# The up projection's weight parts moved by one 64-byte line in SBUF

## The chip, the cores and the metric

The kernel runs on one core of one Trainium2 chip. The metric is device time in microseconds for one execution; it is given as the median of several runs.

## The reference

Three layers work in turn on 512 tokens of width 1024, all in float32: a retention layer, a latent-attention layer, and a third block with pooling, neighbourhood attention and an MLP. The change touches the MLP's up projection alone:

```python
h = rmsnorm(x, norm_mlp_g[l])                                   # (512, 1024)
x = x + jnp.square(jax.nn.relu(h @ w_up[l])) @ w_down[l]        # w_up (1024, 4096), w_down (4096, 1024)
return rmsnorm(x, final_g)
```

## The kernel before

Every matrix product is made of three matmuls. A float32 operand is split into a high part in the format that TensorE takes (`hi`, a copy on ScalarE) and the remainder (`lo = x - hi`, a subtraction on VectorE or GpSimd); then hi by hi, hi by lo and lo by hi are added up in PSUM. `split_dots` (lines 614 to 616) issues them: its first operand is the stationary one, its second the moving one. A row of the profile such as `bank<-xhi,whi` names the moving operand first and the stationary one second.

The large products are done with seven block products in place of eight, on blocks and sums of blocks. In the up projection (`up_product`) the weights are stationary, 128 columns at a time, and the tokens are moving, 256 at a time. It runs over 16 iterations `i` of 128 hidden rows by two; in each there are seven products `f`, each with 4 blocks of the contraction and three matmuls per block. The moving operand of product 0, 1, 4 and 6 is a part of `xhi`/`xlo`, that of 2 and 5 is `dr_hi`/`dr_lo`, that of 3 is `s2u_hi`/`s2u_lo`; the sums behind `dr` and `s2u` are made by VectorE (`hid`) at the opening of the stage.

The weights of iteration i come in two sets, n = 2i and 2i + 1, and go round three places, n % 3. SyncE loads a set into its stage buffer, VectorE adds sums of blocks to it, ScalarE makes the high part (`up_hi`), VectorE the remainder (`up_lo`; for set 1 and half of set 2 GpSimd does it, line 929). `up_set(n)` says which buffers these are: for n % 3 = 0 they are `stage3`, `whi_a`, `wlo_a`; for the others `stage[p % 2]` with `whi[..]`, `wlo[..]`. The down projection that follows (`seven`, with the stage called DN) goes on with the same three places through `seven_stage` and `seven_parts`. There the weights are moving, 512 columns at a time, and parts of the hidden rows are stationary.

The order of the work is written out by hand for each engine, and semaphores hold it together: a set is used when `d_tlo` has counted its remainders, and its buffers are free when `u_m` has counted its products.

Buffers of SBUF stand one after the other in the order in which they are declared, and a scope that ends gives its room back. In bytes of one partition: `stage0` begins at 0, `stage1` at 9216, `whi0` at 18432, `whi1` at 27648, `wlo0` at 36864, `wlo1` at 46080, `whi_a` at 55296, `wlo_a` at 63488, `xhi` at 71680, `xlo` at 88064; `s_hi2` shares its place with `xhi`'s start. All of these are multiples of 128, so they start at the first byte of an even line of 64 bytes. Further on stand small tensors of 56, 192, 32, 128 and 16 bytes, 424 in all, which is six lines and 40 bytes; so what comes after them starts 40 bytes into a line. Some of these scopes begin with a gap of one line (`gap("gap_dr", 1, h)`). With the gaps, `c_hi`, `dr_hi`, `dr_lo`, `s2u_hi`, `s2u_lo`, `v_hi`, `s_hi`, `npt_hi`, `pt_hi`, `vb_hi` and `stage3` start in an odd line, and `hid` and `nv_hi` in an even one, each 40 bytes in.

Of the kernel before, what the change touches and what calls it, by code (L numbers as in the profile page):

```python
# [9 lines left out]
F32R = mybir.dt.float32r  # L10
# [5 lines left out]
P = 128  # L16
# [36 lines left out]

PANEL = 2304
PAN = 2048
QK_REST = 320
PAN_R = (KX - 1) * QK_REST
A0 = 0
# [77 lines left out]
def program(nc, t, out):  # L136
    with ExitStack() as ctx:
        def sb(name, shape, dt=F32, where=ctx):
            return where.enter_context(nc.sbuf_tensor(name, shape, dt))

        def gap(name, lines, where=ctx):
            if lines:
                sb(name, [P, 16 * lines], F32, where)
# [6 lines left out]

        stage = [sb(f"stage{i}", [P, PANEL]) for i in range(2)]
        whi = [sb(f"whi{i}", [P, PANEL], F32R) for i in range(2)]
        wlo = [sb(f"wlo{i}", [P, PANEL], F32R) for i in range(2)]
        edge = stage[1][:, PAN:PAN + 8 * PAD].rearrange("p (a n) -> p a n", a=4)
        with ExitStack() as h:
            whi_a = sb("whi_a", [P, PAN], F32R, h)
            wlo_a = sb("wlo_a", [P, PAN], F32R, h)
        with ExitStack() as h:
# [8 lines left out]
        with ExitStack() as h:  # L167
            s_hi2 = sb("s_hi2", [P, PK, HALF], F32R, h)
            s_lo2 = sb("s_lo2", [P, PK, HALF], F32R, h)
            comb = sb("comb", [P, KF // 2, HALF], F32, h)  # L170
            stage2 = sb("stage2", [P, PAN], F32, h)
        xhi = sb("xhi", [P, KX, SEQ], F32R)
# [39 lines left out]
        with ExitStack() as h:  # L212
# [11 lines left out]
            with ExitStack() as g:  # L224
                c_tok = sb("c_tok", [P, TT, KVLORA], F32, g)
                q_tok = sb("q_tok", [P, TT, QLORA], F32, g)
                k_tok = sb("k_tok", [P, TT, P], F32, g)
                wkr = sb("wkr", [P, QK_REST], F32, g)
                wkr_hi = sb("wkr_hi", [P, QK_REST], F32R, g)
                wkr_lo = sb("wkr_lo", [P, QK_REST], F32R, g)  # L230
            with ExitStack() as g:
# [59 lines left out]
        with ExitStack() as h:  # L291
# [7 lines left out]
            dr_lo = sb("dr_lo", [P, 2, PK, HALF], F32R, h)  # L299
            stage3 = sb("stage3", [P, PAN], F32, h)  # L300
            s2u_hi = sb("s2u_hi", [P, PK, HALF], F32R, h)
# [202 lines left out]
        def own_panel(st):  # L504

            return B0 if st is AO else L0 if st is BO else END

        def up_set(n):

            p = WO + 1 + n % 3  # L510
            return (stage3, whi_a, wlo_a) if n % 3 == 0 else (stage[p % 2], *parts(p))

        def seven_stage(st, d):

            if st is DN:
                return up_set(d + 2)[0]
            i = own_panel(st) % 2
            return (stage[i], stage[1 - i], stage2)[d % 3]

        def seven_parts(st, d):  # L520

            if st is DN:
                hi, lo = up_set(d + 2)[1:]
            else:
                hi, lo = ((whi[0], wlo[0]), (whi[1], wlo[1]), (whi_a, wlo_a))[d % 3]
            return hi[:, 0:PAN], lo[:, 0:PAN]

# [53 lines left out]
        def parts(p):  # L581

            if p in APART:
                return whi_a, wlo_a
            i = (p + sum(p > b for b in APART)) % 2
            return whi[i], wlo[i]
# [25 lines left out]
        def split_dots(pe, dst, a_hi, a_lo, b_hi, b_lo, start, stop, onto=False):  # L612

            pe.matmul(dst, a_hi, b_hi, start=start, stop=False, skip_group_check=onto)  # L614
            pe.matmul(dst, a_hi, b_lo, start=False, stop=False, skip_group_check=onto)  # L615
            return pe.matmul(dst, a_lo, b_hi, start=False, stop=stop, skip_group_check=onto)  # L616
# [5 lines left out]
        def _(sp):  # L622
# [42 lines left out]
            def seven_load(st, d):  # L665

                f, g = divmod(d, st.dq)
                if d >= 3:
                    sp.wait_ge(d_tlo, 2 * (st.at + d - 2))
                if g == 0 and SUMMED[f] is not None:  # L670
                    sp.wait_ge(t_sum, 16 * st.ready[SUMMED[f]])
                sp.dma_start(seven_stage(st, d)[:, 0:PAN], seven_panel(st, f, g)).then_inc(d_ld[(st.at + d) % 3], 16)
# [78 lines left out]
            def up_load(n):  # L751

                i = n // 2
                if n == 0:
                    sp.wait_ge(e_oc, 2 * NS)
                    sp.wait_ge(l_blo, HN // 2)
                elif n < 3:
                    sp.wait_ge(w_lo, 2 * (WO + 2 + n))
                else:
                    sp.wait_ge(d_tlo, 2 * (UA + n - 2))  # L760
                to = up_set(n)[0]
                c, c2 = slice(512 * (i % 4), 512 * (i % 4) + 512), slice(1024 * (i % 2), 1024 * (i % 2) + 1024)
                if n % 2 == 0:
                    sp.dma_start(to[:, 0:512], t["usum"][0, i // 4, :, c]).then_inc(d_ld[(UA + n) % 3], 16)
                    sp.dma_start(to[:, 512:1536], t["w"][UP + 8 + i // 2, :, c2]).then_inc(d_ld[(UA + n) % 3], 16)
                else:
                    sp.dma_start(to[:, 0:512], t["w"][UP + 4 + i // 4, :, c]).then_inc(d_ld[(UA + n) % 3], 16)
                    sp.dma_start(to[:, 512:1024], t["usum"][1, i // 4, :, c]).then_inc(d_ld[(UA + n) % 3], 16)
# [17 lines left out]
        def _(pool):  # L786
# [34 lines left out]
            def weights_lo(st, d):  # L821

                hi, lo = seven_parts(st, d)
                for b in range(2):
                    r = slice(b * PAN // 2, (b + 1) * PAN // 2)
                    pool.wait_ge(d_thi, 2 * (st.at + d) + b + 1)
                    pool.tensor_tensor(lo[:, r], seven_stage(st, d)[:, r], hi[:, r].bitcast(F32), ALU.subtract
                                       ).then_inc(d_tlo, 1)
# [111 lines left out]
        def _(pe):  # L940
# [95 lines left out]
            def seven(st, d, blocks, dst=None, c0=0, c1=512, start=False):  # L1036

                s_hi, s_lo = operand_parts(st, d)
                wh, wl = [w.rearrange("p (k n) -> p k n", k=PK) for w in seven_parts(st, d)]
                f, g = divmod(d, st.dq)  # L1040
                pe.wait_ge(d_slo, st.op + d + 1)
                for kk in range(PK):
                    if kk % 2 == 0:
                        pe.wait_ge(d_tlo, 2 * (st.at + d) + kk // 2 + 1)
                    for a in blocks:
                        r = slice(a * P, (a + 1) * P)
                        to = bank[st.banks[f][a]][:, c0:c1] if dst is None else dst
                        last = split_dots(pe, to, s_hi[:, kk, r], s_lo[:, kk, r], wh[:, kk, c0:c1], wl[:, kk, c0:c1],
                                          (start or g == 0 and f != 4) and kk == 0, g == st.dq - 1 and kk == PK - 1,
                                          f == 4)  # L1050
                return last
# [173 lines left out]
            for q in range(TT):  # L1225
                pe.wait_ge(b_clo, q + 1)
                r = slice(q * P, (q + 1) * P)
                for k in range(KX):
                    if q == 0 and k in (0, 3):
                        pe.wait_ge(w_lo, 2 * (M0 - 1) + 1 + (k > 0))  # L1230
                    if q == 0 and k == KX - 1:
                        pe.wait_ge(b_wl, 8 * HA + 1)
                    wh, wl = ([w[:, k * QK_REST:(k + 1) * QK_REST] for w in parts(M0 - 1)] if k < KX - 1 else
                              [wkr_hi[:, :], wkr_lo[:, :]])
                    last = split_dots(pe, E[q][:, 0:QK_REST], xhi[:, k, r], xlo[:, k, r], wh, wl, k == 0, k == KX - 1)
                last.then_inc(b_ql, 1)
# [373 lines left out]
        def _(act):  # L1610
# [21 lines left out]
            def weights_hi(st, d):  # L1632

                act.wait_ge(d_ld[(st.at + d) % 3], loads(st.at + d))
                for b in range(2):
                    r = slice(b * PAN // 2, (b + 1) * PAN // 2)
                    copy(seven_parts(st, d)[0][:, r], seven_stage(st, d)[:, r], d_thi)
# [1681 lines left out]
```

## Time and profile before

| | us |
|---|---|
| median of 3 runs | 1385.6 |
| lowest, highest | 1385.48, 1385.89 |
| the profiled execution, from its first to its last instruction (its span) | 1385.1 |
| TensorE busy in it | 1367.3 |
| VectorE busy | 1008.2 |
| ScalarE busy | 745.7 |
| GpSimd busy | 305.8 |

Of the profiled execution no other time than its span is given; the median of the runs is 0.5 us above it. Busy times are unions of an engine's instructions. Successive matmuls overlap in the profile, since their ends include the way through the array; so the step from start to start, not the duration, tells how fast a sequence of them goes.

### The profile page before, as it was taken

To read this page: it belongs to the slowest core of one execution; us is meant where nothing else is said; L and a number is where in the kernel's file an instruction comes from. 1 tells how busy PE (TensorE), PEld (TensorE's weight loads), DVE (VectorE), ACT (ScalarE), POOL (GpSimd) and SP (SyncE) were. 2 spreads that over 40 slices of the span, in tenths; PEclk is the share of its full clock that TensorE was granted. 3 is DMA by queue.
4 is the path that set the end of the run, shared out by engine and by line. 5 is a ranking of instruction groups with operands and counts; after the bars stand their busy time and mean duration, and the time that the engine had idled before them with its cause. 6 is when DMAs were issued, how large, how long until landed. Compare 5 with 4: busy or idle time off the path is not lost.

```text
span 1385.1 us, 19133 instructions
## 1 busy us (share of the span) xinstructions
PE 1367.3 (99%) x7308; PEld 1182.2 (85%) x7308; DVE 1008.2 (73%) x1671; ACT 745.7 (54%) x1197; POOL 305.8 (22%) x161
## 2 busy tenths in 40 slices
PE   8999999999999999999999999999999999999998
PEld 7788888888888888888888888778888999998887
DVE  7979687889933755554555479936868887889895
ACT  5453535466544443344334446648956556576554
POOL 2050414110134444333433310025213000000000
PEclk9999999999999999999999999999999999999999
DMA  7458575475367988965796556354122675455552
GB/s 268 165 177 232 196 203 174 141 280 203 135 191 216 320 206 236 279 185 150 227 280 183 164 213 260 140 191 127 53 85 76 176 210 151 144 180 213 191 192 103
DMA packets 53898, 260.37 MB, mean 188 GB/s; under 512 B 5568, under 2 KB 10304, under 8 KB 28224
## 3 DMA queue, kind: packets, MB, share of 16 engines
q1 hardware_dynamic: 37152, 163.04, 33.6%
q0 software_dynamic: 5760, 41.95, 15.4%
q10 hardware_dynamic: 10912, 54.40, 10.9%
q8 instruction: 46, 0.75, 0.2%
q14 instruction: 28, 0.23, 0.0%
HBM read 252.03 MB, written 91.23 MB: 248 GB/s over the span
## 4 chain that ended last, share of the span: by engine, by line
PE 80%; DVE 13%; DMA 3%; ACT 2%; issue 1%; SPq 0%; POOL 0%; DVEq 0%; ACTq 0%; POOLq 0%
PE bank L614 21%; PE bank L616 21%; PE bank L615 21%; PE bank L1336 6%; PE bank L1398 3%; PE bank L1287 3%; DVE wlo L2291 3%; PE bank L1315 1%; DVE wlo_a L2291 1%; DMA v_spill<-v_tok 1%; DMA cols<-in_cols 1%; DMA stage<-in_w 1%; DMA stage<-tsum 1%; DVE ar_lo L2291 1%; DVE xres L2469 1%
## 5 line engine op out<-in xcount | busy, mean ns | idle before, releaser
L793 POOL TENSOR_TENSOR wlo<-stage,whi 128x1024 fp32r<-128x1024 f32 (+2 forms) x68 | 169.1, 2512 | 436.6 <-ACT whi L1618 350.3
L1621 ACT ACTIVATE whi<-stage 128x1024 fp32r<-128x1024 f32 (+2 forms) x155 | 148.2, 1002 | 111.1 <-PE bank L616 92.3
L2291 DVE TENSOR_TENSOR wlo<-stage,whi 128x1024 fp32r<-128x1024 f32 (+1 forms) x133 | 152.8, 1177 | 13.9 <-ACT whi L1621 13.8
L614 PE MATMUL bank<-xhi,whi 128*128 128x256 f32 (+1 forms) x300 | 98.6, 329 | 1.6 <-POOL wlo L929 1.2
L616 PE MATMUL bank<-xhi,wlo 128*128 128x256 f32 (+1 forms) x300 | 98.5, 328 | 0.0
L615 PE MATMUL bank<-xlo,whi 128*128 128x256 f32 (+1 forms) x300 | 98.5, 328 | 0.0
L1618 ACT ACTIVATE whi<-stage 128x1024 fp32r<-128x1024 f32 (+2 forms) x74 | 76.1, 1079 | 19.7 <-issue 14.6
L2291 DVE TENSOR_TENSOR wlo_a<-stage,whi_a 128x1024 fp32r<-128x1024 f32 (+1 forms) x60 | 71.6, 1217 | 15.2 <-ACT whi_a L1621 15.2
L614 PE MATMUL bank<-whi,xhi 128*128 128x512 f32 (+1 forms) x204 | 78.3, 384 | 2.1 <-DVE wlo L2291 1.2
L616 PE MATMUL bank<-whi,xlo 128*128 128x512 f32 (+1 forms) x204 | 77.3, 379 | 0.0
L615 PE MATMUL bank<-wlo,xhi 128*128 128x512 f32 (+1 forms) x204 | 77.2, 378 | 0.0
L1621 ACT ACTIVATE whi_a<-stage 128x1024 fp32r<-128x1024 f32 (+1 forms) x56 | 53.8, 1009 | 21.2 <-PE bank L616 14.0
L614 PEld LDWEIGHTS bank<-xhi,whi 128*128 128x128 f32 x300 | 57.0, 190 | 7.0 <-DVE hid L2501 1.4
L615 PEld LDWEIGHTS bank<-xlo,whi 128*128 128x128 f32 x300 | 57.0, 190 | 5.0
L616 PEld LDWEIGHTS bank<-xhi,wlo 128*128 128x128 f32 x300 | 57.0, 190 | 4.9
L1621 ACT ACTIVATE whi<-oT 128x1024 fp32r<-128x1024 f32 x34 | 34.1, 1052 | 38.1 <-DVE oT L2752 17.9
L842 POOL TENSOR_TENSOR wlo<-stage,whi 128x1024 fp32r<-128x1024 f32 x12 | 30.2, 2532 | 107.0 <-ACT whi L1621 107.0
L2291 DVE TENSOR_TENSOR pt_lo<-bank,pt_hi 128x384 fp32r<-128x384 f32 (+1 forms) x48 | 26.6, 595 | 35.4 <-ACT pt_hi L1621 35.4
L1336 PE MATMUL bank<-xhi,whi 128*128 128x512 f32 x128 | 50.7, 396 | 0.0
L1336 PE MATMUL bank<-xhi,wlo 128*128 128x512 f32 x128 | 50.0, 391 | 0.0
L1336 PE MATMUL bank<-xlo,whi 128*128 128x512 f32 x128 | 49.9, 390 | 0.0
L614 PE MATMUL bank<-ql_hi,whi 128*128 128x512 f32 x120 | 46.9, 391 | 0.0
(499 smaller groups left out, 4332.8 us busy)
## 6 DMA issues: line engine op xcount, KB each, us to landing
stage<-in_w SPq DMA_DIRECT2D x71, 1024.0 KB, 5.0
tsum<-in_w ACTq DMA_DIRECT2D x32, 1024.0 KB, 12.2
stage<-tsum SPq DMA_DIRECT2D x32, 1024.0 KB, 4.8
tsum<-in_w POOLq DMA_DIRECT2D x16, 1024.0 KB, 10.0
tsum<-tsum POOLq DMA_DIRECT2D x16, 1024.0 KB, 9.9
stage<-in_w SPq DMA_DIRECT2D x8, 1152.0 KB, 6.9
usum<-in_w POOLq DMA_DIRECT2D x8, 1024.0 KB, 10.0
stage<-usum SPq DMA_DIRECT2D x32, 256.0 KB, 3.9
```

The source lines that it names most:

```text
L614: pe.matmul(dst, a_hi, b_hi, start=start, stop=False, skip_group_check=onto)
L615: pe.matmul(dst, a_hi, b_lo, start=False, stop=False, skip_group_check=onto)
L616: return pe.matmul(dst, a_lo, b_hi, start=False, stop=stop, skip_group_check=onto)
L793: pool.tensor_tensor(lo[:, r], stage[p % 2][:, r], hi[:, r].bitcast(F32), ALU.subtract).then_inc(w_lo, 1)
L842: pool.tensor_tensor(lo[:, r], a_staged(h, j)[:, r], hi[:, r].bitcast(F32), ALU.subtract).then_inc(g_plo, 1)
L1287: last = pe.matmul(bank[4 + q][:, 0:w], left, right, start=i == 0, stop=i == 4)
L1315: last = pe.transpose(dst[min(kt, 2)][:, at:at + P], prob[:, src:src + P], ident[:, :])
L1336: last = pe.matmul(bank[0][:, :], left[:, k, f], right[:, k, :], start=i == 0, stop=i == 23)
L1398: last = pe.matmul(bank[m][:, :], left[:, k, m * P:(m + 1) * P], right[:, k, :], start=i == 0, stop=i == 23)
L1618: act.activation(parts(p)[0][:, r], stage[p % 2][:, r], ACT.Copy).then_inc(w_hi, 1)
L1621: act.activation(dst, src, ACT.Copy, scale=scale).then_inc(signal, 1)
L2291: dve.tensor_tensor(dst, src, hi.bitcast(F32), ALU.subtract).then_inc(signal, 1)
```

## The change

The up projection reads its weight parts from places that are 64 bytes (`LINE` = 16 float32 elements) off the old ones. For two of the three sets they start 16 columns further into the same buffers, which are wide enough (2304 columns for 2048). For the third set there are two new tensors, `whi_u` and `wlo_u`, that begin one line below `whi_a` and `wlo_a`, at 55232 and 63424; their first lines are the last of `wlo1` and of `whi_a`. The old `up_set` lives on as `third_set` for the down projection, which keeps its places. Staged weights, moving operands, instructions, loads and waits stay as they were.

```diff
+LINE = 16
...
-        wlo = [sb(f"wlo{i}", [P, PANEL], F32R) for i in range(2)]
+        wlo = [sb("wlo0", [P, PANEL], F32R)]
+        with ExitStack() as h:
+            gap("gap_u", PANEL // 16 - 1, h)
+            whi_u = sb("whi_u", [P, PAN], F32R, h)
+            wlo_u = sb("wlo_u", [P, PAN], F32R, h)
+        wlo.append(sb("wlo1", [P, PANEL], F32R))
...
-        def up_set(n):
+        def third_set(n):
 
             p = WO + 1 + n % 3
             return (stage3, whi_a, wlo_a) if n % 3 == 0 else (stage[p % 2], *parts(p))
 
+        def up_set(n):
+
+            x, hi, lo = third_set(n)
+            return (x, whi_u, wlo_u) if n % 3 == 0 else (x, hi[:, LINE:], lo[:, LINE:])
+
         def seven_stage(st, d):
 
             if st is DN:
-                return up_set(d + 2)[0]
+                return third_set(d + 2)[0]
...
             if st is DN:
-                hi, lo = up_set(d + 2)[1:]
+                hi, lo = third_set(d + 2)[1:]
```

## Rows read from the trace of the kernel before

**Rows 1.** The page: busy us, share, instructions; granted clock; last chain by engine.

```profile
PE 1367.3 (99%) x7308; PEld 1182.2 (85%) x7308; DVE 1008.2 (73%) x1671; ACT 745.7 (54%) x1197; POOL 305.8 (22%) x161
...
PEclk9999999999999999999999999999999999999999
...
PE 80%; DVE 13%; DMA 3%; ACT 2%; issue 1%; SPq 0%; POOL 0%; DVEq 0%; ACTq 0%; POOLq 0%
```

**Rows 2.** Windows: stretch, length, busy us of each engine, clock, DMA share, GB/s.

```profile
1061.00:1075.00 14.00, 12.01 (x97) 11.29 (x96) 13.57 (x18) 10.15 (x15) 4.91 (x3) 1.00 0.26 70
...
1075.00:1227.00 152.00, 152.00 (x1269) 152.00 (x1268) 122.18 (x197) 91.69 (x138) 3.32 (x4) 1.00 0.59 167
```

**Rows 3.** Timeline of TensorE, up projection: start us, us, instruction.

```profile
1062.12 0.36 PE L614 MATMUL bank<-xhi,whi_a 128*128 128x256 f32 x1
...
1101.74 0.28 PE L614 MATMUL bank<-xhi,whi 128*128 128x256 f32 x1
...
1107.50 0.28 PE L614 MATMUL bank<-dr_hi,whi 128*128 128x256 f32 x1
...
1108.94 0.28 PE L614 MATMUL bank<-s2u_hi,whi 128*128 128x256 f32 x1
...
1110.38 0.28 PE L614 MATMUL bank<-dr_hi,whi 128*128 128x256 f32 x1
...
1111.82 0.28 PE L614 MATMUL bank<-xhi,whi_a 128*128 128x256 f32 x1
...
1227.02 0.40 PE L614 MATMUL bank<-whi,dr_hi 128*128 128x512 f32 x1
```

**Rows 4.** Groups by form, 1061 to 1227.1 us: count, busy us, mean ns.

```profile
L614 PE MATMUL bank<-xhi,whi 128*128 128x256 f32 x172 | 48.8, 284 | 1.6 <-POOL wlo L929 1.2 <-DVE xlo L2291 0.4
...
L614 PE MATMUL bank<-xhi,whi_a 128*128 128x256 f32 x84 | 23.9, 284 | 0.0
```

**Rows 5.** Timeline of TensorE, second layer, weights moving, latent rows stationary.

```profile
460.02 0.28 PE L615 MATMUL bank<-wlo,c_hi 128*128 128x256 f32 x1
...
461.94 0.28 PE L616 MATMUL bank<-whi,c_lo 128*128 128x256 f32 x1
```

**Rows 6.** Timeline of TensorE, down projection.

```profile
1234.53 0.39 PE L614 MATMUL bank<-whi_a,dr_hi 128*128 128x512 f32 x1
...
1237.93 0.39 PE L614 MATMUL bank<-whi,s_hi 128*128 128x512 f32 x1
...
1243.37 0.39 PE L614 MATMUL bank<-whi,dr_hi 128*128 128x512 f32 x1
```

**Rows 7.** Timeline of TensorE, first layer.

```profile
73.12 0.39 PE L614 MATMUL bank<-v_hi,s_hi 128*128 128x512 f32 x1
...
76.97 0.39 PE L616 MATMUL bank<-v_hi,s_lo 128*128 128x512 f32 x1
```

**Rows 8.** Timeline of TensorE, neighbourhood attention, six matmuls and the next.

```profile
966.73 0.28 PE L614 MATMUL bank<-npt_hi,nv_hi 128*128 128x256 f32 x1
...
967.41 0.29 PE L1464 MATMUL bank<-nz 128*128 128x256 f32 x1
```

**Rows 9.** Groups by form, whole run, attention of the second layer.

```profile
L614 PE MATMUL bank<-pt_hi,vb_hi 128*128 128x256 f32 x16 | 4.6, 290 | 0.0
...
L615 PE MATMUL bank<-pt_lo,vb_hi 128*128 128x256 f32 x16 | 4.5, 283 | 0.0
```

**Rows 10.** Groups of VectorE by form, 1055 to 1385 us.

```profile
L2291 DVE TENSOR_TENSOR wlo<-stage,whi 128x1024 fp32r<-128x1024 f32 x67 | 80.1, 1218 | 11.4 <-ACT whi L1621 11.4
L2291 DVE TENSOR_TENSOR wlo_a<-stage,whi_a 128x1024 fp32r<-128x1024 f32 x33 | 39.6, 1220 | 6.7 <-ACT whi_a L1621 6.7
L2291 DVE TENSOR_TENSOR dr_lo<-hid,dr_hi 128x1024 fp32r<-128x1024 f32 x13 | 15.9, 1223 | 11.7 <-ACT dr_hi L1621 11.7
```

**Rows 11.** Opening of the up projection: GpSimd's timeline, waits of 1060 to 1076 us.

```profile
1064.75 3.06 POOL L929 TENSOR_TENSOR wlo<-stage,whi 128x1024 fp32r<-128x1024 f32 x1 [1.90 <-ACT whi L1621]
...
PE bank L614 <- POOL wlo L929: 1.2, 1, 1.2
...
PE bank L614 <- DVE xlo L2291: 0.4, 1, 0.4
```

## The prediction

> **What bounds the kernel now.** I read the page first. TensorE is busy for 1367.3 of 1385.1 us, the chain that ended last stands on it for 80%, and its granted clock is at the top in every slice, which is the 2.4 GHz level [rows 1]. So a change pays only by what it does to TensorE's matmuls or to a wait in front of them. The busy share says nothing of that by itself, because matmuls overlap in the profile; what counts is the step from one start to the next.
>
> Second, the busy time by stretches, for the up projection alone. From 1075 to 1227 us TensorE is busy 152.00 of 152.00 us, VectorE 122.18, ScalarE 91.69 and GpSimd 3.32; in the opening, 1061 to 1075 us, TensorE is idle for 14.00 - 12.01 = 2.0 us [rows 2]. In the body of the stage TensorE is the only limit. In the opening others decide.
>
> Third, the timeline of TensorE in that body, matmul by matmul. One iteration takes seven products of twelve matmuls each (4 blocks of the contraction, three hi/lo combinations). Four products stream `xhi`/`xlo`, two stream `dr_hi`/`dr_lo`, one streams `s2u_hi`/`s2u_lo`, and all have the weight parts as stationary operand. From 1101.74 to 1107.50 us there are 48 starts of x products: 5.76 us / 48 = 120.0 ns. From 1107.50 to 1108.94 twelve of dr: 1.44 / 12 = 120.0 ns. To 1110.38 twelve of s2u: 120.0 ns. To 1111.82 twelve of dr again: 120.0 ns [rows 3]. The stage has 16 x 7 x 12 = 1344 such matmuls, 16 x 4 x 12 = 768 of them on x (the rows of the first combination count 172 + 84 = 256, times 3 combinations [rows 4]) and 576 on dr and s2u. 1344 x 0.120 = 161.3 us is what the change can touch.
>
> **The change, part by part.** It removes and adds no instruction, no transfer and no wait. It moves operands: in the stage's 64 hi copies on ScalarE the output, in the 61 remainders on VectorE and 3 on GpSimd the output and one input, and in the 1344 weight loads the source. All move by 64 bytes. `stage`, the loads into it, `x`, `dr` and `s2u` stay where they are, and so does the down projection, which keeps the old places.
>
> TensorE. Count lines of 64 bytes by the order of allocation. Before, every weight part starts on an even line, at its first byte; so does x. `dr` and `s2u` start 40 bytes into an odd line, since five small tensors of 424 bytes stand ahead of them and a gap of one line. After, the weight parts start on an odd line. So before, x shares the parity of the weights and dr and s2u do not; after, x does not and dr and s2u do. If parity cost anything, the rows of x and of dr would differ now. They are both 120.0 ns [rows 3].
>
> The pairs that arise are also seen elsewhere. Moving on an even line with stationary on an odd one, at 256 columns, is the product with `c_hi`: 16 steps from 460.02 to 461.94 us, 1.92 / 16 = 120.0 ns [rows 5]. At 512 columns, moving even and stationary odd (`whi_a` on `dr_hi`) takes (1237.93 - 1234.53) / 15 = 226.7 ns, and both even (`whi` on `s_hi`, the third operand set) (1243.37 - 1237.93) / 24 = 226.7 ns [rows 6]. Both odd (`v_hi` on `s_hi` of the first layer) takes (76.97 - 73.12) / 17 = 226.5 ns [rows 7]. The three agree within what two decimals of a start can tell. So I take nothing for the 1344 matmuls: the bound from rows 3 and 5 is a few hundredths of a ns each, below 0.1 us in all.
>
> Both ends outside that: there are short runs of 256 columns that go at another pace. The values product of the third layer (`npt` on an odd line, `nv` on an even one, both 40 bytes in) goes at (967.41 - 966.73) / 6 = 113.3 ns [rows 8], 6.7 ns less. The attention product of the second layer (`pt` and `vb`, both on odd lines) has one combination that lasts 290 ns where the other lasts 283 [rows 9], 7 ns more. Those are the prices of the rivals below. I don't take them, because the first runs in two pieces of 128 columns and in sixes, the second follows a matmul of 384 columns in threes, and neither is the unbroken stream of the up projection, to which rows 3 and 5 are nearest.
>
> VectorE, ScalarE, GpSimd. The remainder of 1024 columns takes 1218 ns on VectorE where all three operands are on even lines, 1220 ns where the staged input is on an odd line (`stage3`), 1223 ns for `dr_lo` with hi and lo on odd lines [rows 10]. The mean differs by 5 ns at most, so 61 x 5 ns = 0.3 us, and it lies behind TensorE: VectorE has 152 - 122 = 30 us of room in the body [rows 2]. If that cover were gone, 0.3 us would be the price. ScalarE has 152 - 92 = 60 us of room for the 64 copies.
>
> The opening. Here a wait ends on a moved instruction: GpSimd's remainder of the third set starts at 1064.75, takes 3.06 us in that row, and TensorE waits 1.2 us for it; later it waits 0.4 us for VectorE's `xlo`, which is not moved [rows 11]. The first wait is partly given back by the second. If the GpSimd instruction changed by as little as VectorE's (5 in 1218, 0.4%), it would be 0.01 us; I take nothing and allow 0.2 us either way.
>
> Sum: 0 on the span of 1385.1 us. The median of the runs shown is 1385.6, 0.5 us above that span; no change leaves it there. I forecast 1385.6 us, and 1385.0 to 1386.2 for this case (0.1 + 0.3 + 0.2 us).
>
> **The rivals.**
>
> Faster: part of the 120 ns is a clash of the two reads, and x is freed of it. 256 columns at 2.4 GHz are 106.7 ns, so 13.3 ns of each step are something else. At 512 columns the rest is the same, 226.7 - 213.3 = 13.3 ns. Should it be the weight load and the stream meeting in the same lines, the 768 matmuls on x would then stand as `npt` and `nv` stand: one line apart in parity and at the same byte in it. At 113.3 ns they save 768 x 6.7 = 5.1 us: 1380.5 us. For it: rows 8, the only pair with just that relation, and the fastest run of 256 columns in the rows. Against: dr, s2u and `c_hi` are on the other parity already and pay 120.0 all the same [rows 3, 5]. It decides (over 2.8 us, 0.2%, about what a measurement of this kernel can tell from no change) from 3.6 ns per matmul on x.
>
> The Trainium skill (TensorE: Matmul & The Clock Gate, section Back-to-back issue gap) gives N / 2.4 + 2.5 ns for the isolated gap at the high clock, 109.2 ns for 256 columns. The trace doesn't agree, with 120.0 ns; were the whole 10.8 ns a matter of lines and gone for x, that would be an estimate by that page of 8.3 us, 1377.3 us.
>
> Slower: dr and s2u now meet the weights in odd lines. Place: the 576 matmuls of three of the seven products. Price: 7 ns, as `pt` on `vb` in rows 9, 576 x 7 = 4.0 us: 1389.6 us. It decides from 2.8 / 576 = 4.9 ns each. Against it stands that x is on the weights' own parity now and pays nothing more [rows 3], and that both odd at 512 columns costs nothing [rows 7].
>
> Were both true at once, -5.1 + 4.0 = -1.1 us is no change again.
>
> The edit doesn't do what it says. That can be: the line of 64 bytes may be no unit of this memory at all. Then the time is that of the forecast, and it shares its chance.
>
> **How the numbers follow.** No change 0.78: every sustained run, of all pairs, goes at one pace. Faster by the first rival 0.13, for the one pair of rows 8 that fits. Slower by the second 0.09. Time: 1385.6. The range needs 8 in 10; the first case alone holds 0.78 in 1385.0 to 1386.2, so I reach a little towards both others, to paces of 3.4 ns less on x (768 x 3.4 = 2.6 us) and of 3.3 ns more on dr and s2u (576 x 3.3 = 1.9 us): 1383.0 to 1387.5. Faster 0.13, same 0.78, slower 0.09.
>
> **What would show it.** In the changed kernel's timeline of TensorE, 48 starts of x products in the body should again take 5.76 us, and twelve of dr or s2u 1.44 us. If x takes 5.4 us, the first rival holds; if dr takes 1.5 us, the second. VectorE's remainders should stay within 1210 to 1230 ns, and the step from the stage's first matmul to the first of the down projection within 0.3 us of 164.9 us (1062.12 to 1227.02 [rows 3]). The prediction is wrong if the pace depends on a relation that none of the pairs in the rows has: the new weights start at the first byte of an odd line, and no operand in rows 3 to 9 does.

## The result and the profile after

The changed kernel takes 1378.46 us (median of four runs, 1377.80 to 1380.29) where the kernel before takes 1385.54 us beside it (four runs, 1385.07 to 1385.89). The ratio is 0.995, with a 95% interval of 0.9936 to 0.9964: faster by 7.1 us, or 0.5%. The forecast of no change was wrong, and the time lies below its range.

The page of the changed kernel, with the same lines as [rows 1]:

```profile
PE 1361.3 (99%) x7308; PEld 1175.3 (85%) x7308; DVE 1011.2 (73%) x1671; ACT 745.4 (54%) x1197; POOL 306.3 (22%) x161
...
PEclk9999999999999999999999999999999999999999
...
PE 82%; DVE 11%; DMA 2%; ACT 2%; issue 1%; SPq 0%; POOL 0%; DVEq 0%; ACTq 0%; POOLq 0%
```

TensorE is still what the run stands on, the same 7308 matmuls, at the same granted clock of 2.4 GHz. It is 6.0 us less busy. The span is 1376.3 us, and the profiled run took 1378.31 us.

The timeline of TensorE through the up projection answers to [rows 3]. Line numbers are 11 higher in this kernel, and the third set is now called `whi_u`:

```profile
1060.36 0.36 PE L625 MATMUL bank<-xhi,whi_u 128*128 128x256 f32 x1
...
1083.44 0.28 PE L627 MATMUL bank<-xhi,wlo_u 128*128 128x256 f32 x1
1083.78 0.36 PE L625 MATMUL bank<-xhi,whi 128*128 128x256 f32 x1
...
1089.51 0.28 PE L625 MATMUL bank<-xhi,whi 128*128 128x256 f32 x1
...
1095.16 0.28 PE L625 MATMUL bank<-dr_hi,whi_u 128*128 128x256 f32 x1
...
1099.40 0.28 PE L625 MATMUL bank<-xhi,whi 128*128 128x256 f32 x1
...
1103.37 0.28 PE L627 MATMUL bank<-xhi,wlo 128*128 128x256 f32 x1
1103.91 0.39 PE L625 MATMUL bank<-xhi,whi 128*128 128x256 f32 x1 [0.27 <-DVE eight L3156]
...
1105.39 0.28 PE L625 MATMUL bank<-dr_hi,whi 128*128 128x256 f32 x1
...
1106.75 0.28 PE L625 MATMUL bank<-s2u_hi,whi 128*128 128x256 f32 x1
...
1108.11 0.28 PE L625 MATMUL bank<-dr_hi,whi 128*128 128x256 f32 x1
...
1109.47 0.28 PE L625 MATMUL bank<-xhi,whi_u 128*128 128x256 f32 x1
...
1114.91 0.28 PE L625 MATMUL bank<-dr_hi,whi 128*128 128x256 f32 x1
...
1218.27 0.40 PE L625 MATMUL bank<-whi,dr_hi 128*128 128x512 f32 x1
```

Read it as steps. The stage takes 1218.27 - 1060.36 = 157.91 us, where it took 164.91 [rows 3]: 7.0 us less, which is the difference of the medians. From 1109.47 the 48 starts of x take 5.44 us, 113.3 ns each, and the twelve of dr, s2u and dr before them 1.36 us each, 113.3 ns too: all seven products went faster, not those on x alone. But from 1089.51 to 1095.16 the 48 of x take 5.65 us, 117.7 ns each, and the 36 of dr, s2u and dr from there to 1099.40 take 4.24 us, 117.8. The pace changes at 1099.40, where x on `whi` follows dr on `whi_u` with no stall between them: the 35 steps from there to 1103.37 take 3.97 us, 113.4 ns each, and behind the short stall at 1103.37 it is 113.3 to the end of the stage. It had changed the other way, from 113.3 to 117.8, at the long step at 1083.44 (0.34 us).

The stage also starts 1.76 us earlier than before, but that is no gain of the change: 1.4 us of it arise between 854 and 912 us, and against the traces of six other whole kernels below (one of them with before's up projection as it was) before's trace has the same 1.3 to 1.4 us more there. From the down projection to the end both take the same, 1376.3 - 1218.27 = 158.0 us and 1385.1 - 1227.02 = 158.1.

The windows, as in [rows 2]:

```profile
1060.30:1073.30 13.00, 10.92 (x89) 10.32 (x88) 12.67 (x17) 9.64 (x13) 3.84 (x2) 1.00 0.25 72
1073.30:1218.30 145.00, 144.67 (x1269) 144.31 (x1269) 121.94 (x197) 91.56 (x138) 3.32 (x4) 1.00 0.63 176
```

The same 1269 matmuls of the body take 145 us instead of 152. VectorE has the same 122 us to do in them, so its room has shrunk from 30 us to 23. The waits of TensorE in the stage and the groups of VectorE by form:

```profile
PE bank L625 <- POOL wlo L940: 1.2, 1, 1.2
PE bank L1007 <- DVE h_tok L2487: 0.5, 1, 0.5
PE bank L625 <- DVE xlo L2302: 0.4, 1, 0.4
PE bank L625 <- DVE eight L3156: 0.3, 1, 0.3
```

```profile
L2302 DVE TENSOR_TENSOR wlo<-stage,whi 128x1024 fp32r<-128x1024 f32 x67 | 80.2, 1220 | 8.2 <-ACT whi L1632 8.2
...
L2302 DVE TENSOR_TENSOR wlo_u<-stage,whi_u 128x1024 fp32r<-128x1024 f32 x15 | 17.9, 1222 | 4.6 <-ACT whi_u L1632 4.4
```

GpSimd's 1.2 us and `xlo`'s 0.4 us are as in [rows 11], and the remainders take 1220 and 1222 ns as in [rows 10]. New is a wait for VectorE's `eight`, the work on the accumulators that TensorE now reaches too early.

That wait counts for more than its 0.3 us. The matmul behind it starts 1103.91 - 1060.36 = 43.55 us after the first of the stage; the same one of the kernel before, without such a wait, starts 1106.06 - 1062.12 = 43.94 us after it:

```profile
1106.06 0.28 PE L614 MATMUL bank<-xhi,whi 128*128 128x256 f32 x1
```

So the first quarter of the stage (336 of 1344 matmuls) gains only 0.4 us, and 6.6 of the 7.0 us come behind the wait: 1218.27 - 1103.91 = 114.36 us, where it took 1227.02 - 1106.06 = 120.96.

### The profile page after: what moved, and what is told of

It reads as the page before. It is cut to its first block, busy times and chain, and to the rows that moved or that the text cites. A ratio compares the mean times of both kernels' runs of the same rounds, so it can differ in the third digit from the quotient of the medians.

```text
span 1376.3 us, 19133 instructions
## 1 busy us (share of the span) xinstructions
PE 1361.3 (99%) x7308; PEld 1175.3 (85%) x7308; DVE 1011.2 (73%) x1671; ACT 745.4 (54%) x1197; POOL 306.3 (22%) x161
## 4 chain that ended last, share of the span: by engine, by line
PE 82%; DVE 11%; DMA 2%; ACT 2%; issue 1%; SPq 0%; POOL 0%; DVEq 0%; ACTq 0%; POOLq 0%
PE bank L625 22%; PE bank L627 22%; PE bank L626 22%; PE bank L1347 6%; PE bank L1409 3%; PE bank L1298 3%; DVE wlo L2302 2%; PE bank L1326 1%; DMA stage<-in_w 1%; DMA v_spill<-v_tok 1%; DVE wlo_a L2302 1%; DMA cols<-in_cols 1%; DVE ar_lo L2302 1%; DVE xres L2480 1%; PE bank L1489 1%
## 5 line engine op out<-in xcount | busy, mean ns | idle before, releaser
L626 PE MATMUL bank<-ql_lo,whi 128*128 128x512 f32 x120 | 46.7, 390 | 0.0
L627 PE MATMUL bank<-ql_hi,wlo 128*128 128x512 f32 x120 | 46.7, 390 | 0.0
```

## The experiments

**Place**, below, is how many bytes past a multiple of 256 an operand starts, counted by the order of allocation. In the kernel before, the weight parts and x stand at place 0, dr and s2u at 232. In the changed kernel two sets of weight parts stand at 64, the third at 192. Steps are from start to start on TensorE, in the steady stretches of the up projection.

**Which part of the change does it?** Four kernels, side by side with the kernel before (1385.77 us, 27 runs).

Two lines instead of one:

```diff
-LINE = 16
+LINE = 32
-            gap("gap_u", PANEL // 16 - 1, h)
+            gap("gap_u", PANEL // 16 - 2, h)
```

> All weight parts of the up projection moved by two lines (128 bytes) instead of one, so they start on even lines again. If the parity of the line decides (theory A: weight loads that start in an odd line go faster), the pace is back at 120.0 ns and the time at 1385.5 us. If any start off the old 512-byte grid does (theory B), the pace is 113 to 114 ns and the time about 1378.5 us.

1384.19 us, ratio 0.9983 (0.9972 to 0.9995); every operand on every set goes at about 118.7 ns, and the stage takes 164.32 us. Some 1.5 us of that (an estimate, 16 x (213.3 - 118.7) ns) are no matter of places. In this profile TensorE, less than a microsecond after it went on from its waits in the opening, has the lower clock of 1.2 GHz for 3.4 us, in which the steps are 213.3 ns; the eighth column is the granted clock:

```profile
1066.90:1070.40 3.50, 3.50 (x19) 3.50 (x18) 3.50 (x5) 3.34 (x4) 0.00 (x0) 0.51 0.00 0
```

The profiles of the third kernel of these four and of the one at 48 bytes below have the same stretch, the others don't. The pace is neither 120.0 nor 113.3: parity of the line is not what counts, and moving by 128 bytes isn't nothing either.

Only the two sets, the third at its old place:

```diff
-            return (x, whi_u, wlo_u) if n % 3 == 0 else (x, hi[:, LINE:], lo[:, LINE:])
+            return (x, hi, lo) if n % 3 == 0 else (x, hi[:, LINE:], lo[:, LINE:])
```

> Only the two sets in whi/wlo are moved by a line, the third (whi_a, wlo_a) stays on even lines. If each weight load's own place decides (A or B), matmuls on whi go at 113 to 114 ns and those on whi_a at 120.0; a third of the sets' matmuls are old, so the gain is about two thirds of 7.0 us: 1380.8 us. If the change only tips the whole stream into another rhythm that then holds (theory C), both kinds go at one pace, 113 to 114 or 120.

1383.74 us, 0.9984 (0.9973 to 0.9996). The timeline of TensorE:

```profile
1105.60 0.28 PE L625 MATMUL bank<-dr_hi,whi 128*128 128x256 f32 x1
...
1107.01 0.28 PE L625 MATMUL bank<-s2u_hi,whi 128*128 128x256 f32 x1
...
1109.84 0.28 PE L625 MATMUL bank<-xhi,whi_a 128*128 128x256 f32 x1
...
1114.15 0.28 PE L625 MATMUL bank<-xhi,whi 128*128 128x256 f32 x1
```

dr on a moved set: (1107.01 - 1105.60) / 12 = 117.5 ns (117.8 over many such). x on the unmoved set: (1114.15 - 1109.84) / 36 = 119.7 (120.0 over many). The pace goes with the set, and 113.3 comes up only for eight steps of x in the opening.

The changed kernel with dr, s2u (and `stage3` between them) 64 bytes lower, at 168:

```diff
-            gap("gap_dr", 1, h)
+            gap("gap_dr", 0, h)
```

> The changed kernel with dr, s2u and stage3 one line lower, so that dr and s2u are on even lines and the weights on odd ones. If the place of the weights alone decides (A, B), the up projection stays at 113 to 114 ns on all operands, about 1378.5 us. If the relation of stream and load decides (theory R), products on dr and s2u change their pace and those on x don't. The down projection, whose stationary operand moves with dr, is 226.7 ns if stationary parity is nothing there.

1383.10 us, 0.9979 (0.9968 to 0.9991); x on the two sets 113.3 ns; on the third 117.8 where it follows dr, and 113.3 where it follows x on the two sets; dr and s2u 118 to 120. So dr and s2u, which hadn't moved in the change, lose its gain by moving. The down projection, which also uses them, went from 152.38 to 153.31 us up to the last matmul.

The same edit to the kernel before, with the weight parts untouched:

> The kernel before with dr, s2u and stage3 one line lower: weights on even lines, dr and s2u on even ones as well. If the place of the weights alone decides (A, B), the up projection stays at 120.0 ns throughout, about 1385.5 us. If the relation decides (R), products on dr and s2u leave 120.0 and those on x don't.

1383.59 us, 0.9984 (0.9973 to 0.9995). Its timeline:

```profile
1106.43 0.29 PE L614 MATMUL bank<-dr_hi,whi 128*128 128x256 f32 x1
...
1107.81 0.28 PE L614 MATMUL bank<-s2u_hi,whi 128*128 128x256 f32 x1
...
1109.17 0.28 PE L614 MATMUL bank<-dr_hi,whi 128*128 128x256 f32 x1
...
1110.53 0.28 PE L614 MATMUL bank<-xhi,whi_a 128*128 128x256 f32 x1
...
1114.83 0.28 PE L614 MATMUL bank<-xhi,whi 128*128 128x256 f32 x1
```

s2u and dr take 1.36 us for twelve, 113.3 ns; x takes 4.30 us for 36, 119.4 (120.0 from its second product on). The stage takes 162.43 us, 2.5 less than before: about a third of its gain is had with the weights where they were, and the down projection takes back 0.9 us as in the kernel above. It is the relation of stream and weights that counts.

**Is there a simple rule for the distance?** Four other distances, one run each beside one of before (1385.47 us); the third set moves down by as much as the others move up.

```diff
-LINE = 16
+LINE = 8    # the others: 12, 20, 24
-            gap("gap_u", PANEL // 16 - 1, h)
+            sb("gap_u", [P, PANEL - LINE], F32, h)
```

> All weight parts moved by 32 bytes instead of 64. Theory R: what counts is the byte distance d of the moving operand from the weights that are loaded meanwhile, modulo 128; the runs so far are fast (113.3 or 117.8 ns) at d = 40 and 64 and slow (118.6 to 120.0) at 0 and 104, d = 24 (the product with c) also slow. For the third set the shift is downwards. Here, for the two sets, d = 96 for x and 72 for dr and s2u: dr and s2u fast, x slow or near it. Theory P, that only the parity of lines counts: the weights are on even lines, so dr and s2u slow and x slow, as before the change, 120.0 ns on all.

> All weight parts moved by 48 bytes. Theory R, two sets: d = 80 for x and 56 for dr and s2u; 56 lies between two fast distances, so dr and s2u at 113.3 ns; x at 80 tells where the fast window ends. Theory P (parity of lines): even lines as before the change, 120.0 ns on all.

> All weight parts moved by 80 bytes. Theory R, two sets: d = 48 for x, fast at 113.3 ns, and 24 for dr and s2u, slow at 120.0. Theory P: odd lines as in the changed kernel, 113.3 ns on all.

> All weight parts moved by 96 bytes. Theory R, two sets: d = 32 for x, at the lower edge of the window, and 8 for dr and s2u, slow at 120.0 ns. Theory P: odd lines as in the changed kernel, 113.3 ns on all.

1382.80, 1387.79, 1384.43 and 1385.23 us; the steps stand in the table further down. No parity and no single window of distances fits them. At 48 bytes one place had two paces: 117.8 ns up to a stall of 0.98 us at 1104.7 us, 123.3 after it.

**Is it the weights' place, and does history count?** Beside before at 1386.63 us (21 runs). First the pair of the latent rows of the second layer, moved 40 bytes lower, in the kernel before and then in the changed one:

```diff
-            gap("gap_c", 1, h)
+            sb("gap_c", [P, 6], F32, h)
-            gap("gap_ql", 0, h)
+            sb("gap_ql", [P, 10], F32, h)
```

> The kernel before, with c_hi and c_lo of the second layer alone moved, 40 bytes lower, to the first byte of an odd line; the up projection is as before. Its 384 matmuls of 256 columns stream weights from even lines over c and go at 120.0 ns. Theory R (the distance of stream and load decides): they come into the relation that x has in the changed kernel, so 113.3 ns, or 117.8: 2.6 or 0.8 us less. Theory P (odd lines of the loaded operand are enough): c was on odd lines already, 120.0 and no change.

> The changed kernel and the move of c together. If the two gains are independent, the sum of both: 1378.5 us less 0.8 to 2.6. If c's move gives nothing, 1378.5.

1389.73 us, 1.0023 (1.0012 to 1.0035), and 1383.38, 0.9978 (0.9967 to 0.9989). The 256-column products on `c` [rows 5] fall from 120.0 to a mean of 117.2 ns, but the 512-column ones on `c` rise from 226.7 to 232 to 234, and so do those on `ql`, which was not moved: a price, about 3 us in the second layer, where I looked for a gain.

Then the streams instead of the weights, in the kernel before: everything from x on one line up, so that every set stands to the streams as the third set does in the changed kernel, 64 bytes below x (the two other sets stand 64 above it there).

```diff
         gap("gap_a", 256)
+        gap("gap_x", 1)
```

> The kernel before with a gap of one line ahead of x: the weights stay where they were, and x, dr, s2u and all else behind them go one line up, so that all of the up projection's distances are those of the changed kernel. Theory R: 117.8 or 113.3 ns in the up projection, 4 to 7 us less there, as in the changed kernel. Theory P (the place of the weights): 120.0 ns. Other stages get other distances too, so the whole time says less than the stage.

1397.38 us (two runs), 1.0075 (1.0046 to 1.0105). The up projection does gain, to 162.81 us, at 113.3 ns in its first stretches and 117.8 then: the changed kernel's two paces with the weights where before had them. The loss is elsewhere: about 8 us ahead of the stage (against before's trace), and the down projection, at 156.62 us instead of 152.38, nearly all of it 512 columns wide.

Last, the changed kernel with a small break ahead of each iteration:

```diff
                     pe.wait_ge(u_r, i - 1)
+                    pe.transpose(bank[4 * (i % 2) + 3][:, HALF:HALF + P], ident[:, :], ident[:, :])
```

> The changed kernel with one more transposition of 128 columns ahead of each iteration from the third, which breaks the sequence 14 times. Theory C (for this relation there are two rhythms, 117.8 and 113.3 ns, and each restart settles which): the pace can change at each break, and the mean lies between them, 1378 to 1383 us. If the slow rhythm before 1103 us in the changed kernel came from something else going on early in the stage, the pace is 117.8 early and 113.3 late again.

1382.80 us, 0.997 (0.9959 to 0.9981). The pace is now 113.3 or 117.8 ns for a stretch, and changes mostly at the breaks: x of the third set, where it follows dr, has 113.3, 113.3, 117.8, 113.3, 113.3 in its five turns. It also changes without a break, from 117.8 to 113.3, three of the five times that x on the two sets follows dr on the third, as in the changed kernel at 1099.40.

**The disputed cost by itself.** TensorE alone, nothing else running (a cut from its loop):

```diff
+    for kk in range(4):
+        c = slice(b + 512 * g + kk * P, b + 512 * g + (kk + 1) * P)
+        x = slice(a + 512 * kk, a + 512 * kk + 256)
+        pe.matmul(dst, w_hi[:, c], s_hi[:, x], start=kk == 0, stop=False)
+        pe.matmul(dst, w_hi[:, c], s_lo[:, x], start=False, stop=False)
+        last = pe.matmul(dst, w_lo[:, c], s_hi[:, x], start=False, stop=kk == 3)
```

with b (weights) stepped by 8 bytes at a = 0, then a (streams) at b = 0. In the second kernel x is 512 columns wide.

> Nothing of the reference is computed: TensorE alone streams the same 12-matmul product (hi, lo, hi; 256 columns) over and over, with the two weight parts placed 0, 8, 16 ... 248 bytes past the two streams (first way), and then the streams as far past the weights (second way); at every place 48 matmuls three times, the first two after TensorE has waited for its own last result, the third after one matmul of 128 columns. Theory D (the distance alone sets the pace): one pace per place, the same three times, the first way at d equal to the second at 256 - d; 120.0 ns at 0, 24 and 104 bytes, 113.3 at 64 and 40. Theory C (the distance allows several rhythms and the restart picks one): at 40 and 64 bytes 113.3 in some of the three and 117.8 in others. Theory N (other engines' traffic makes the extra): without VectorE, ScalarE and the transfers every place goes at 113.3 ns or less.

> The same bare sweep with 512 columns, 24 matmuls three times at every place, places in falling order. Theory D: 226.7 ns at 0, 24 and 104 bytes, and about 6.7 ns less, 220 ns, wherever 256 columns go at 113.3, since what is over the columns' own 213.3 ns is the same 13.3 or 6.7 ns. Theory C: several paces for one place, 226 to 235 ns, as in the kernel with the latent rows moved. Theory N: at or below 220 ns at every place.

The first takes 1206.59 us, the second 1214.24. The timeline of the first at place 0, and then at 64 the three times; each pair of rows is 31 steps apart:

```profile
55.73 0.28 PE L48 MATMUL bank<-s_lo,w_hi 128*128 128x256 f32 x1
...
59.45 0.28 PE L49 MATMUL bank<-s_hi,w_lo 128*128 128x256 f32 x1
...
198.07 0.28 PE L48 MATMUL bank<-s_lo,w_hi 128*128 128x256 f32 x1
...
201.58 0.28 PE L49 MATMUL bank<-s_hi,w_lo 128*128 128x256 f32 x1
...
203.90 0.28 PE L48 MATMUL bank<-s_lo,w_hi 128*128 128x256 f32 x1
...
207.55 0.28 PE L49 MATMUL bank<-s_hi,w_lo 128*128 128x256 f32 x1
...
209.63 0.28 PE L48 MATMUL bank<-s_lo,w_hi 128*128 128x256 f32 x1
...
213.14 0.28 PE L49 MATMUL bank<-s_hi,w_lo 128*128 128x256 f32 x1
```

Place 0: 3.72 / 31 = 120.0 ns, all three times. Place 64: 3.51 / 31 = 113.2, then 3.65 / 31 = 117.7, then 113.2 again. These are before's pace and the two paces of the changed kernel, without VectorE, ScalarE, GpSimd or a transfer: theory N falls, C stands. Against the up projection, weights at the place named and x at 0 (ns):

| place of the weights | bare, three times | x in the up projection |
| --- | --- | --- |
| 0 | 120.0 | 120.0 (before) |
| 32 | 118.3 | 118.4 |
| 48 | 117.8 | 117.8, later 123.3 |
| 64 | 113.3, 117.8, 113.3 | 113.3 and 117.8 (changed) |
| 80 | 118.7 | 118.7 |
| 88 | 113.3, 116.7, 113.3 | 113.3 and 116.7, on the third set 117.3 (a kernel further down) |
| 96 | 117.4, 118.7, 117.3 | 117.4, later 118.7 |
| 128 | 118.7, 120.0, 120.0 | 118.7 (two lines) |
| 160 | 120.0 | 119.8 to 120.2 |
| 176 | 118.1 | 117.8 |
| 192 | 117.8 | 113.3 and 117.8 (changed) |
| 208 | 116.7 | 116.7 |
| 224 | 116.7 | 116.7 and 117.8 |

Theory D holds in part. Stream moved by 256 - d does as weights moved by d for each whole number of 32 bytes (at 32, 118.3 and 118.4; at 128 only one time in three: 118.7, 120.0, 120.0 and three times 118.7); at other places not always (8: 115.5 against 120.0). And dr at 168, which went at 113.3 beside weights at 0 in the kernel before, goes at 120.0 bare.

With 512 columns, the timeline of the second kernel at place 0 and at 64, pairs of rows 15 steps apart:

```profile
627.53 0.39 PE L49 MATMUL bank<-s_hi,w_lo 128*128 128x512 f32 x1
...
630.93 0.39 PE L49 MATMUL bank<-s_hi,w_lo 128*128 128x512 f32 x1
...
487.45 0.40 PE L49 MATMUL bank<-s_hi,w_lo 128*128 128x512 f32 x1
...
490.95 0.39 PE L49 MATMUL bank<-s_hi,w_lo 128*128 128x512 f32 x1
```

3.40 / 15 = 226.7 at 0, 3.50 / 15 = 233.3 at 64. So 64 is among the best places for 256 columns and costs 6.7 ns at 512, where 0 is among the best (120 does as well): no place goes below 226.6, and 28 of the other 31 weights' places lie between 228 and 235. Moving `c`, dr or x, which 512-column products share, lost accordingly: beside weights at 0, `c` at 192 and dr at 40 go at 232 to 234 in the kernel and at 233 bare. But the bare sweep does not give every pace of the kernel: dr at 232 goes at 226.7 in the down projection [rows 6] and at 231.1 bare, dr at 168 at 228.9 and 233.1. The expectation of 220 ns at 512 was wrong.

**Can it be better still?** The changed kernel with the third set at 64 too, then with all three at 88, then the changed kernel itself once more; before takes 1386.45 us (10 runs).

```diff
-            gap("gap_u", PANEL // 16 - 1, h)
+            gap("gap_u", PANEL // 16 - 3, h)
```

```diff
-LINE = 16
+LINE = 22
-            gap("gap_u", PANEL // 16 - 1, h)
+            sb("gap_u", [P, PANEL - 42], F32, h)
```

> All three sets of the up projection's weight parts start 64 bytes past a multiple of 256 (in the changed kernel the third set starts 192 past one). In the bare sweep 64 allowed 113.3 and 117.8 ns and 192 gave 117.8 three times out of three. Theory D+C (distance allows, restart picks): x on the third set can now lock at 113.3 by itself, so the up projection keeps 113.3 for more of its length: 1376.5 to 1378.5 us against 1378.5 of the changed kernel, whose up projection spends about two fifths at 117.8 (0.4 x 1344 x 4.5 ns = 2.4 us). Rival (the third set only inherits the rhythm of its neighbours): no change, 1378.5 us within 0.5.

> All three sets start 88 bytes past a multiple of 256. The bare sweep gave 113.3, 116.7 and 113.3 ns there. Theory D+C: the up projection at 113.3 or 116.7, 1344 x 113.3 to 116.7 ns and the same opening: 1376 to 1381 us. Rival (the sums dr and s2u, which stand at another distance, or the larger period of the real products pull the pace elsewhere): 118 to 120 ns, 1383 to 1386 us.

> The changed kernel once more, beside the two others on the same chip: 1378.5 us. If a restart picks the rhythm, its profile may show 113.3 and 117.8 ns in other stretches than the first one did; if the placement alone fixes where which pace holds, in the same stretches.

1379.26 us (six runs, 1378.31 to 1384.26; why two of them took 1383.3 and 1384.3 is open), 0.9959 (0.9943 to 0.9976); 1381.37, 0.9963 (0.9948 to 0.9977), the two sets at 116.7 and 113.3 in turn, the third at 117.3 in every turn; and 1379.89, 0.9953 (0.9936 to 0.9969). In the second all three sets have the same place, 88, and yet not the same pace: the place modulo 256 is not all. (Modulo 512 the third set is at 344 and the two others at 88; the bare sweep stops at 248.) In the third the changed kernel has 113.3 ns from about 1073 us to the end and no long stretch at 117.8: the same program on another run takes another of the two paces. The first has 113.3 from about 1071 us on. Neither gained by it. TensorE's waits in the body, of the changed kernel again and of the one with the third set at 64:

```profile
PE bank L625 <- DVE eight L3156: 1.1, 1, 1.1
```

```profile
PE bank L625 <- DVE eight L3156: 1.0, 2, 0.5
```

The stage takes 158.23 and 158.38 us against 157.91. The stretch at 117.8 ns in the first profile, from 1083.78 to 1099.40 us or 132 matmuls, cost 132 x 4.5 ns = 0.6 us against 113.3 (the expectation's two fifths of the stage and 2.4 us were too much), and where it is saved it comes back in longer stalls for `eight`: steps of 1.34, and of 0.82 and 0.76 us, for the one of 0.54 there. Up to the matmul behind the first of these stalls the two take 43.87 and 43.26 us, against 43.55: in the first quarter of the stage, and in the kernel with the third set at 64 once more later, it is VectorE that TensorE now waits for. No version beats the changed kernel by more than the runs scatter.

## Why the prediction was wrong

**TensorE's term is the step that failed:** "So I take nothing for the 1344 matmuls". It measured -8.1 us, since the mean step of the stage's 1344 is 114.0 ns and not 120.0 (1344 x 6.0); about 1 us of it goes back, most of it to the long steps at 1083 and 1103 us, and 7.0 are left. Two things were wrong in it. The variable was parity of a 64-byte line, and x against dr in [rows 3] was to show that parity costs nothing. Parity has no part in it (two lines: 118.7, not 120.0). That x at 0 and dr at 232 both gave 120.0 is two relations with one price, not proof that relations have no price; bare, 232 gives 117.7 or 120 according to which of the two is moved. And "the pairs that arise are also seen elsewhere" was not so: [rows 5] to [rows 7] have the pair's parity, not its distance, and two of the three have 512 columns, for which place 0 is among the best and not among the worst. The prediction named just this as what would undo it: a relation that none of the pairs has.

**The first rival** looked in the right place and at the right rows: part of the 120 ns hangs on how stream and weights lie to each other. That it is a clash of the two reads is not shown. [rows 8] is a pair 64 bytes apart, at 113.3 ns, and was weighed down because it is short (its stationary operand, at 168, stands below the stream, at 232, as the third set stands below x). It was priced for the 768 matmuls on x only, 5.1 us: dr and s2u, at 232 against 64, took the pace as well, and part of the stage runs at 117.8. What spoke against it, dr on the other parity at 120.0, was the wrong variable again.

**The fixed part.** "At 512 columns the rest is the same, 13.3 ns" was read as a cost of every matmul. It isn't fixed: at 256 columns it is 6.7 to 23 ns, by place and start. By the Trainium skill (TensorE: Matmul & The Clock Gate, Back-to-back issue gap) the isolated gap of a matmul is 2.5 ns over the columns' time at the high clock. No steady stretch of 256 columns in these runs comes below 113.3, 6.7 over. The Trainium skill's SBUF — State Buffer (Who interferes with whom) gives TensorE two read ports, one for the stream and one for the weights, independent of each other. From that alone one would not expect what the bare sweep shows: with TensorE alone, the step of the same matmuls goes from 113.3 to 129.8 ns by their relative place. Whether the ports have to do with it no run here shows.

**The slower rival** (dr and s2u dearer by 7 ns) did not come: they gained. Its price was the difference of two durations in [rows 9], 290 and 283 ns, and not of steps.

**VectorE, ScalarE, GpSimd:** right. The remainders take 1220 to 1224 ns and GpSimd's still holds TensorE for 1.2 us. Not foreseen is that a faster TensorE finds VectorE's `eight` late, 0.3 us here and up to 1.1 in other runs.

**What lies around the span:** "0.5 us above that span" was wrong as a constant; it is 2.0 us in the changed kernel (1378.31 against 1376.3) and 1.9 to 2.2 in the profiled runs of the experiments. The profiled execution of before, whose own time isn't given, has the 1.4 us more between 854 and 912 us in its span, so that span lay too near to the median.

Open stays what in TensorE or the memory makes these rhythms. Shown is that it needs only TensorE, the place of stream and weights to each other, and the start. Why multiples of 32 bytes behave nearly by distance alone and others don't, what period the place has, and why dr at 168 goes at 113.3 in the kernel and 120.0 bare (its four blocks stand 1024 bytes apart and not 2048) was not tried.

## What to carry to other kernels

Where TensorE is the bound, set its step from start to start against columns / 2.4 GHz, and if several ns are left, try the weights at another place relative to the stream: here 4% of a stage for no instruction more. Move the operand that no other product shares, and try it by column count, since the best place for 256 columns was a poor one for 512. A pair of operands "seen elsewhere" in a trace is evidence only at the same distance, width and order of matmuls.

## What the runs showed of the hardware

A steady stream of matmuls falls into one of a few rhythms, steady to 0.1 ns over some ten us and more (113.3, 116.7, 117.8, 118.7, 120.0, 123.3 at 256 columns). A long step can move it to another and need not: the one of 0.34 us at 1083 us took the changed kernel from 113.3 to 117.8 ns, and left it at 113.3 when that kernel ran again. Where one operand changes to another at another distance, the rhythm often carries over (dr at the pace of x on each set; `ql` slowed by `c`), but it can change there without a stall too (at 1099.40). Two runs of one program can so differ by 0.6 us in the pace of its matmuls with no difference in the work; here a wait for VectorE took that up, and the time stayed.
